# Twelve transpositions in one run, index scores one slot later, and three smaller moves in a two-block transformer kernel

**Profiler page.** How to read it: one execution, slowest core, us unless ns; L and a number is a source line. 1 busy time by engine, 2 the same in 40 slices (tenths; PEclk the granted TensorE clock), 3 DMA queues, 4 the chain that set the end, 5 groups by cost and what they waited for, 6 DMA issues and landing times.

```text
span 1057.7 us, 17811 instructions
## 1 busy us (share of the span) xinstructions
PE 1035.2 (98%) x6745; PEld 881.0 (83%) x6745; DVE 733.4 (69%) x1569; ACT 591.5 (56%) x1188; POOL 2.6 (0%) x10
## 2 busy tenths in 40 slices
PE   5999999999999999999999999999999999999997
PEld 3777777788996779989898988889989898888886
DVE  4635466786687767798689775658787688765565
ACT  4523245554365556558767774445578667655444
POOL 0000000000000000000000000000000000000000
PEclk9999999999999999999999999999999999999999
DMA  9898661223342225555455556666455456555662
GB/s 324 274 327 266 184 215 52 60 60 99 84 117 80 71 60 145 140 163 148 129 154 151 156 161 197 186 192 180 137 157 153 133 142 164 158 173 173 188 216 81
DMA packets 203548, 165.38 MB, mean 156 GB/s; under 512 B 7100, under 2 KB 172712, under 8 KB 203464
## 3 DMA queue, kind: packets, MB, share of 16 engines
q1 hardware_dynamic: 202944, 163.28, 52.7%
q0 software_dynamic: 192, 0.66, 0.2%
q10 hardware_dynamic: 328, 0.32, 0.1%
HBM read 163.18 MB, written 1.05 MB: 155 GB/s over the span
## 4 chain that ended last, share of the span: by engine, by line
PE 88%; DVE 6%; ACT 2%; issue 2%; DMA 1%; SPq 1%; ACTq 0%; DVEq 0%
PE pj L2084 23%; PE pj L2086 22%; PE pj L2085 22%; DVE w_lo L1338 2%; PE tr L2651 2%; PE ac L2446 1%; PE pj L2179 1%; PE tr L2312 1%; PE ac L2589 1%; PE sc L2432 1%; PE sc L2300 1%; PE ac L2326 1%; ACT w_hi L836 1%; DMA ada_raw<-in_ada_w_dram 1%; PE sc L2435 1%
## 5 line engine op out<-in xcount | busy, mean ns | idle before, releaser
L1338 DVE TENSOR_TENSOR w_lo<-raw,w_hi 128x1024 fp32r<-128x1024 f32 (+2 forms) x258 | 309.4, 1202 | 155.4 <-ACT w_hi L836 154.2
L836 ACT ACTIVATE w_hi<-raw 128x1024 fp32r<-128x1024 f32 (+2 forms) x258 | 267.6, 1040 | 97.3 <-PE pj L2086 90.1
L2084 PE MATMUL pj<-h_hi,w_hi 128*128 128x256 f32 (+1 forms) x960 | 297.8, 310 | 0.5 <-DVE m_lo L1744 0.2
L2086 PE MATMUL pj<-h_hi,w_lo 128*128 128x256 f32 (+1 forms) x960 | 291.2, 303 | 0.0
L2085 PE MATMUL pj<-h_lo,w_hi 128*128 128x256 f32 (+1 forms) x960 | 291.0, 303 | 0.0
L2084 PEld LDWEIGHTS pj<-h_hi,w_hi 128*128 128x128 f32 x960 | 183.6, 191 | 16.6 <-issue 8.1
L2086 PEld LDWEIGHTS pj<-h_hi,w_lo 128*128 128x128 f32 x960 | 183.7, 191 | 7.3
L2085 PEld LDWEIGHTS pj<-h_lo,w_hi 128*128 128x128 f32 x960 | 183.9, 192 | 6.2
L2084 PE MATMUL pj<-w_hi,h_hi 128*128 128x512 f32 x344 | 137.4, 399 | 0.4 <-DVE h_lo L1412 0.4
L2086 PE MATMUL pj<-w_hi,h_lo 128*128 128x512 f32 x344 | 134.2, 390 | 0.0
L2085 PE MATMUL pj<-w_lo,h_hi 128*128 128x512 f32 x344 | 134.1, 390 | 0.0
(11 more groups left out here) (376 smaller groups left out, 1480.9 us busy)
## 6 DMA issues: line engine op xcount, KB each, us to landing
raw<-in_w_in_dram SPq DMA_DIRECT2D x152, 512.0 KB, 3.8
ada_raw<-in_ada_w_dram SPq DMA_DIRECT2D x48, 512.0 KB, 8.7
raw<-in_even_w_in_dram SPq DMA_DIRECT2D x28, 512.0 KB, 7.9
raw<-in_w_branch_dram SPq DMA_DIRECT2D x24, 512.0 KB, 3.6
raw<-in_w_out_dram SPq DMA_DIRECT2D x16, 512.0 KB, 4.2
raw<-in_odd_w_in_dram SPq DMA_DIRECT2D x11, 512.0 KB, 4.0
raw<-in_even_w_out_dram SPq DMA_DIRECT2D x8, 512.0 KB, 3.9
raw<-in_odd_w_out_dram SPq DMA_DIRECT2D x8, 512.0 KB, 3.9
```

The costliest lines, as they stand in the source:

```text
L836: last = nc.scalar.activation(hi, src, ACT.Copy)
L1338: last = nc.vector.tensor_tensor(lo, src, hi.bitcast(F32), ALU.subtract)
L2084: nc.tensor.matmul(dst, lh, rh, start=first, stop=False)
L2086: return nc.tensor.matmul(dst, ll, rh, start=False, stop=final)
```

**Old kernel.**

| what | value |
|---|---|
| median time | 1059.17 us |
| time of the profiled execution | 1059.68 us |
| span of the profiled execution | 1057.7 us |
| TensorE busy | 1035.2 us, 98% of the span |
| VectorE busy | 733.4 us, 69% |
| ScalarE busy | 591.5 us, 56% |
| transfer share from 0 to 26.4 / 52.9 to 79.3 / 470 to 740 us | 0.98 / 1.07 / 0.57 |
| TensorE idle in all, from the two rows above | 22.5 us |
| of that, before its first transposition | 9.2 us |
| second block, first layer's attention | about 450 to 720 us |

**Computes.**

```python
rel = jax.nn.relu(jnp.einsum('bqhd,bsd->bqhs', qi, k_idx))
isc = jnp.einsum('bqh,bqhs->bqs', wi, rel).astype(jnp.float32)
isc = jnp.where(kpos[None, None, :] <= qpos[None, :, None], isc, -jnp.inf)
ival, idx = lax.top_k(isc, top)
...
s = jnp.einsum('bqhd,bqkhd->bhqk', qc, k_g).astype(jnp.float32) * scale
p = jax.nn.softmax(s, axis=-1).astype(v.dtype)
```

**Modification.**

1. Second block: the twelve transpositions of a duo come in one run, four slots after its scores. The first two heads go into the `sc` banks, the last two into the `tr` banks.
2. Index scores move from slots 15 and 23 to 16 and 24, and wait for the transpositions' copies. The first rotation of index queries moves from slot 11 to 5.
3. VectorE's reciprocals of the softmax sums move ahead of the rotations and the scores of their slot.
4. First block, odd layer: the first scores move from the start of slot 10 into slot 9, between its keys (`kn`) and values (`vm`); VectorE evacuates slot 10 after the keys of slot 11.
5. 1,024 of the 1,536 constant columns that were loaded at chunk 7 (512 KB: 128 rows of 4 bytes each) are loaded at chunk 28.

```diff
-TURN_SLOT = {s + 3 + e: 2 * n + e for s, n in DUO_SLOT.items() for e in range(2)}
+TURN_SLOT = {s + 4: n for s, n in DUO_SLOT.items()}
-IDX_SLOT = {12: 0, 15: 1, 19: 2, 23: 3}
-KI_SLOT, QI_SLOT = 4, {11: 0, 13: 1}
+IDX_SLOT = {12: 0, 16: 1, 19: 2, 24: 3}
+KI_SLOT, QI_SLOT = 4, {5: 0, 13: 1}
...
+                if r == L0_IN:
+                    for a, b in ((K_PRC, K_ID), (K_ID + P, K_END)):
+                        sp.dma_start(const[:, a:b], t["consts"][:, a:b]).then_inc(rows_in, 16)
...
                 if r == 7:
-                    for a, b in ((0, K_ID), (K_ID + P, K_END)):
-                        sp.dma_start(const[:, a:b], t["consts"][:, a:b]).then_inc(const_in, 16)
+                    sp.dma_start(const[:, 0:K_PRC], t["consts"][:, 0:K_PRC]).then_inc(const_in, 16)
...
-                    src = tr[:, (TB + use) % 2, :]
+                    src = sc[:, i % 2, :] if kind == "p" and i % 4 < 2 else tr[:, (TB + use) % 2, :]
...
-                if 1 <= s <= L1_IN:
+                if 1 <= s <= L1_IN and s != WKV_SLOT[1]:
                     l1_evacuate(s - 1)
...
                 if s == WKV_SLOT[1]:
                     for i in range(4, C_HEADS):
                         keys_evacuate(i)
+                    l1_evacuate(s - 1)
...
+                    if s - 1 in PAIR_SLOT:
+                        head_reciprocal(2 * PAIR_SLOT[s - 1])
+                        head_reciprocal(2 * PAIR_SLOT[s - 1] + 1)
                     if s in QI_SLOT:
...
                         split_lo(pos(s, lay) + AHEAD)
-                    if s - 1 in PAIR_SLOT:
-                        head_reciprocal(2 * PAIR_SLOT[s - 1])
-                        head_reciprocal(2 * PAIR_SLOT[s - 1] + 1)
...
-                if s in L1_PAIR:
+                if s in L1_PAIR and L1_PAIR[s]:
                     l1_scores(L1_PAIR[s])
...
-                        project(C0 + s, moving=ready)
+                        if s == WKV_SLOT[0]:
+                            project(C0 + s, only="kn")
+                            l1_scores(0)
+                            project(C0 + s, only="vm")
+                        else:
+                            project(C0 + s, moving=ready)
...
+                def all_turned(s):
+                    done = [u for u, (slot, (kind, _)) in enumerate(TURNS2) if kind == "p" and slot < s]
+                    if done:
+                        pe.wait_ge(tr_free, TB + lay * NT2 + done[-1] + 1)
...
                     if s in IDX_SLOT:
+                        all_turned(s)
                         index_scores(IDX_SLOT[s])
...
                     if s in TURN_SLOT:
-                        for v in (2 * TURN_SLOT[s], 2 * TURN_SLOT[s] + 1):
-                            bank_t = turn2_bank(TR2_OF[("p", v)], TURN_SLOT[s] // 2 * 2 + 1)
-                            pe.wait_ge(prob2_set, lay * 48 + 2 * v + 2)
+                        n = TURN_SLOT[s]
+                        pe.wait_ge(is_relu, lay * HEADS + 2 * len([m for m in IDX_SLOT if m <= s]))
+                        pe.wait_ge(tr_free, TB + lay * NT2 + TR2_OF[("p", 4 * n)])
+                        pe.wait_ge(prob2_set, lay * 48 + 8 * n + 8)
+                        for v in range(4 * n, 4 * n + 4):
+                            bank_t = sc[:, v % 2, :] if v % 4 < 2 else tr[:, (TB + TR2_OF[("p", v)]) % 2, :]
                             for j in range(3):
                                 last = nc.tensor.transpose(bank_t[:, P * j:P * j + P], soft[v % 4][:, P * j:P * j + P], ident)
                             last.then_inc(tr_done, 1)
```

More of the change, by code:

```diff
@@ L337, in turns_block2 @@
         if s in TURN_SLOT:
-            out += [(s, ("p", 2 * TURN_SLOT[s] + e)) for e in range(2)]
+            out += [(s, ("p", 4 * TURN_SLOT[s] + e)) for e in range(4)]
     return out + [(s, ("mt", (half, n))) for s, half in MERGE_TURN.items() for n in range(2)]
@@ L538, in build_program @@
             sem("misc_in"), sem("stored"))
+        rows_in = sem("rows_in")
         ones_set, eps_set, lam_set = sem("ones_set"), sem("eps_set"), sem("lam_set")
@@ L1614, in _ @@
                     after(nc.vector.tensor_scalar(subln, vec[:, V_SUBLN:V_SUBLN + 1], 0.5 * (1.0 - LAM_INIT), None, ALU.mult))
-                    dve.wait_ge(const_in, 32)
+                    dve.wait_ge(const_in, 16)
                 for i in L0_SPLITS.get(s, []):
@@ L1830, in _ @@
             two_norms_rsqrt(2, 2)
+            dve.wait_ge(rows_in, 32)
             tile_cols = ((0, 128), (128, 384))
@@ L2116, in chunk_terms, with project @@
                 return [(wh[:, k, :], wl[:, k, :], h_hi[:, k, EARLY[lay]], h_lo[:, k, EARLY[lay]]) for k in range(kt)], SEQ
-            def project(c, lay=None, part=(0.0, 1.0), moving=None, order=range(KT)):
+            def project(c, lay=None, part=(0.0, 1.0), moving=None, order=range(KT), only=None):
                 chunks = B1_CHUNKS if lay is None else B2_CHUNKS
@@ L2126, in project @@
                 for kind, i, _ in chunk_groups(*chunks[c]):
+                    if only not in (None, kind):
+                        continue
                     g = of[(kind, i)]
@@ L2641, in _ @@
                         bank_t = turn2_bank(TR2_OF[("cf", 0)], 3)
+                        if lay == 0:
+                            pe.wait_ge(rows_in, 32)
                         pe.wait_ge(lf_set, lay + 1)
```

**Outcome.** New time over old: 1.0036, so close to no change.

The changed kernel took 1062.81 us (median of 7 runs, 1061.74 to 1064.06) beside 1059.11 us for the kernel before (7 runs, 1058.11 to 1060.13): a ratio of 1.0036, with a 95% interval of 1.0024 to 1.0047. It is slower, by 3.7 us by the medians. The profiled execution took 1062.81 us, with a span of 1061.0 us.

What follows compares the result with a forecast made beforehand. The prediction took TensorE, busy 98% of the span, to bound the kernel. It summed 1.1 (first duos) + 1.0 (opening) + 0.2 (odd layer) = 2.3 us off 1059.17, about 1056.9 us, range 1054.6 to 1059.4.

Steps and rivals of the forecast that it cites:

- The step that failed: Whole kernel: TensorE is busy 98% of the span and loses no work, so the question is which waits go.
- The odd layer: First block: early first scores save the 0.5 us exponentials wait, against up to 0.6 us for keys; 0.2 us gained.
- The opening: Kernel's start: 512 KB less ahead of the conditioning matrix's transfer saves 1.0 us of TensorE's 1.5 us wait.
- The first duo: Both second-block layers: reciprocals ahead of the rotation remove 0.24 us stretch and 0.3 us idle each, about 1.1 us.
- That joining runs saves nothing by itself: Second-block transpositions: 0.11 us each in runs of six or eight, so no fixed price per run; nothing saved.
- The way to the other side: Second block: later index scores and four ScalarE copies open waits, some 5 us, about 1062 us; slower by over 0.2%: 0.11.

**Why the prediction was wrong.**

The forecast was 1056.9 us, 2.3 us faster; the kernel became 3.7 us slower.

**The step that failed** is the first: TensorE is busy 98% of the span, so "the question is which waits go". It didn't ask which waits come, and put the move of the index queries' first rotation from slot 11 to slot 5 (a slot is one weight chunk in the program's list) at nothing, without a reason. This move is the main cause of the slowdown. It puts 2.8 us of VectorE work (four operations, 451.07 to 453.88 us) ahead of a weight split, at a place where VectorE had been busy 16.17 of 16.84 us in layer 0 and 15.33 of 16 us in layer 1. TensorE then waits 1.79 + 0.72 us for the half of the weights that VectorE makes, and takes 2.92 us longer in layer 0 and 2.90 us longer in layer 1 to reach the scores of the first duo (the first four heads). With this rotation alone put back the ratio to the kernel before went from 1.0036 to 0.9984, 5.5 us; with it alone moved in the kernel before, the ratio was 1.0049, 5.2 us slower. VectorE's 69% over the whole span hid that it had next to nothing to spare at each layer's start. Taken apart by ratios, the change without the rotation's move and without the odd layer's two edits gains 0.0030 (3.2 us); the odd layer's edits take 0.0014 of that back, and the rotation 0.0052.

**The odd layer** was put at 0.2 us gained: 0.5 us of waiting for exponentials saved, against up to 0.6 us for keys. The stretch lost 2.3 us instead. The wait of up to 0.6 us was read at the wrong place: at the first keys TensorE waits 0.26 us, with and without the early scores, and the 0.55 us stand at the second keys (slot 11). The forecast took early scores for early exponentials. But the scores push the value products back by 2.9 us, and ScalarE, in its fixed order, has the values' evacuation and three splits ahead of the exponentials. Their maxima were ready at 332.05 us; the first exponential began at 335.56 us. TensorE waited 1.92 us, and the next eight matmuls then took 4.62 us instead of 2.97, at a granted clock of 0.63 on average and 0.50, that is 1.2 GHz, from 338 to 340 us. With the scores put back the stretch shrank by 3.2 us, from 21.82 to 18.63 us, about half of it waiting and half the lower clock. That is 0.9 us less than the kernel before takes, because VectorE's new order (slot 10 evacuated after slot 11's keys) removes the 0.55 us wait at the second keys. In whole times, putting the scores back gave 0.8 us with the rotation in slot 5 and 1.9 us with it in slot 11, and the 95% intervals overlap both times; how much of the 3.2 us stays in the time is open.

The Trainium skill, page "PSUM — Partial Sum Buffer", section "Engine vs sequencer instructions", says that the queues of ScalarE and VectorE are strictly first in, first out; the trace agrees, by the 3.5 us between ready maxima and the first exponential. The Trainium skill, page "TensorE: Matmul & The Clock Gate", section "What's actually happening", says that the granted clock has two levels only; the row of 0.50 fits the lower one.

**The opening** was to save 1.0 us of a 1.5 us wait for the conditioning matrix. This was right in mechanism and a little small: the wait in that place fell from 1.52 to 0.30 us, and from the end of the opening's norm (47.42 and 46.69 us) to the last of these matmuls TensorE gained 1.42 us. Over all profiles, the wait there is 1.52 and 0.86 us in the two kernels with all constants early, and 0.30 us once and nothing four times in the five with 512 KB of them later, so the gain lies between 0.9 and 1.9 us. The 0.73 us before that also appear with only the rotation moved (46.58 us), so they aren't the change's.

**The first duo** was to gain 1.1 us in both layers; the traces show 0.52 us in each, 1.04 us. The cause given, a rotation ahead of the reciprocals on VectorE, holds: with only the rotation moved out of the way, and the reciprocals where they were, the same 0.52 us is gained. It is gained, too, with the rotation back in slot 11 and the other parts of the change in (27.84 us from the first duo's scores to its values, for 28.36 before), so it doesn't need the rotation's move. Whether the reciprocals' new place does it there, or the joined run, wasn't separated.

**That joining runs saves nothing by itself** was right: from the first duo's values to the last duo's, TensorE takes 131.48 us before and 131.39 us after, and twelve transpositions in one run take 0.66 + 0.66 us.

**The way to the other side** that was named came near the time, 1062 us, by luck: its mechanism, index scores a slot later and four copies in a row on ScalarE, didn't occur. TensorE has no idle time from 466 to 740 us and from 780 to 1050 us of the changed kernel, the stretches where these lie. With the rotation and the odd layer as before, and these moves in, the kernel took 0.9970 of the time before, 3.2 us less.

**What to carry to other kernels.**

Before moving work earlier on an engine that "has room", look at that engine's busy time in the slots where it lands, and at what stands behind it in the same queue: here 2.8 us in a full stretch cost 2.9 us each time, on an engine that was 69% busy overall. Producing an operand earlier helps only if its consumer's queue gets to it earlier; list what stands ahead of the consumer, and what the move itself delays there. A change of several parts can hold a gain and a larger loss; aligning the same instruction in both traces and taking differences of differences finds the place of each.

**What was not expected of the hardware.**

Six of the seven profiled executions (the kernels before and after, and five with parts of the change undone or moved alone) hold one or two short stretches in which TensorE's granted clock falls to its lower level, 1.2 GHz: seven in all. They lie at three places, and what TensorE did before each was one of two things.

- At the second block's start, three of the seven: from about 432 us in the kernel before, from 430 us with only the rotation moved, from 428 us with rotation and first scores put back. Each begins 2 to 3 us after the first of 16 matmuls of one column (the sums of squares). It costs 1.5 us: from these sums to the spread of the norm's factors TensorE takes 6.4 to 6.5 us, for 5.0 us in the other four.
- In the odd layer, both kernels with the early scores, within 1 us after the 1.92 us wait: in the changed kernel 4.62 us for eight matmuls that take 2.97 us in the kernel before, 1.65 us more.
- At layer 1's start, two of the three kernels with the rotation in slot 5, within 1 us after the 1.8 us wait for split weights. Here it costs only 0.5 us, because the second wait, 0.7 us in the changed kernel, is gone when TensorE is slower.

The same waits and the same sums stand in other profiles without a fall: four of eight waits of 1.8 to 1.9 us are followed by one, and three of the seven groups of sums at the second block's start. What decides it stays open, and no run tried a wait by itself. The unprofiled executions vary with the clock too: the changed kernel's span was 1059.7 us in the two runs with a mean granted clock of 0.998 and 0.999, and 1061.8 and 1062.2 us in those with 0.995 and 0.993. That is as large as many a change, so a single profile can show a gain or a loss of 1.5 us that isn't the change's.
